# MLA preparation: the cached token tile passes through the chain of stages as the third instead of the tenth

**Profiler page.** How to read it: one execution, slowest core, us unless ns; L and a number is a source line. 1 busy time by engine, 2 the same in 40 slices (tenths; PEclk the granted TensorE clock), 3 DMA queues, 4 the chain that set the end, 5 groups by cost and what they waited for, 6 DMA issues and landing times. The chain is left out here.

```text
span 2398.3 us, 36438 instructions
## 1 busy us (share of the span) xinstructions
PE 2247.9 (94%) x14536; PEld 1586.7 (66%) x14536; DVE 1292.0 (54%) x2418; ACT 943.5 (39%) x1939; POOL 307.9 (13%) x458
## 2 busy tenths in 40 slices
PE   6999999899999998989999999999999999889898
PEld 4656865685567776864866577657854777768657
DVE  3642764564656465583546247555545654855732
ACT  2422113553255265483224221135521652745721
POOL 0410001000100013022324000010011000220323
PEclk9999999999999999999999999999999999999999
DMA  7600100100010000113276001001001100002022
GB/s 237 247 36 29 57 18 1 55 2 15 17 63 2 4 5 7 37 37 133 79 255 224 29 1 57 19 17 39 1 15 38 42 1 8 1 7 72 2 88 88
DMA packets 75039, 124.93 MB, mean 52 GB/s; under 512 B 25778, under 2 KB 38962, under 8 KB 73332
## 3 DMA queue, kind: packets, MB, share of 16 engines
q1 hardware_dynamic: 73816, 121.64, 14.7%
q10 hardware_dynamic: 1056, 0.96, 0.2%
HBM read 105.38 MB, written 17.20 MB: 51 GB/s over the span
## 5 line engine op out<-in xcount | busy, mean ns | idle before, releaser
L666 PE MATMUL psum<-arena 128*32 128x128 f32 (+9 forms) x9392 | 1483.4, 389 | 54.2 <-ACT arena L1322 11.9
L666 PEld LDWEIGHTS psum<-arena 128*32 128x32 f32 (+3 forms) x9392 | 921.6, 150 | 541.6 <-issue 408.1
L670 PE MATMUL psum<-ident,arena 128*128 128x128 f32 (+1 forms) x2248 | 333.4, 278 | 67.7 <-ACT arena L1586 31.4
L1767 DVE TENSOR_TENSOR arena<-arena 128x32 f32<-128x32 f32 (+10 forms) x686 | 307.7, 494 | 111.3 <-ACT arena L1462 42.6
L670 PEld LDWEIGHTS psum<-ident,arena 128*128 128x128 f32 (+1 forms) x2248 | 251.6, 140 | 153.8 <-issue 103.5
L666 PE MATMUL psum<-k_parts,q_parts 96*128 96x384 f32 (+2 forms) x1000 | 267.3, 362 | 17.2 <-ACT arena L1497 6.0
L2061 DVE TENSOR_REDUCE st<-psum 128x1 f32<-128x1152 f32 (+1 forms) x144 | 177.9, 1236 | 52.4 <-PE psum L666 52.1
L2156 DVE TENSOR_REDUCE st<-psum 128x1 f32<-128x1152 f32 (+1 forms) x144 | 174.6, 1236 | 51.9 <-PE psum L666 51.4
L666 PEld LDWEIGHTS psum<-k_parts,q_parts 96*128 96x128 f32 (+1 forms) x1000 | 168.4, 190 | 35.3 <-issue 16.9
L1497 ACT ACTIVATE arena<-psum,st 128x1152 f32<-128x1152 f32 (+1 forms) x144 | 162.5, 1128 | 51.0 <-DVE st L2061 43.5
L1767 DVE TENSOR_TENSOR arena<-psum,arena 128x512 f32<-128x512 f32 (+2 forms) x104 | 57.1, 564 | 227.6 <-PE psum L666 227.6
(11 more groups left out here) (149 smaller groups left out, 1704.4 us busy)
## 6 DMA issues: line engine op xcount, KB each, us to landing
arena<-in_ada_w SPq DMA_DIRECT2D x12, 2048.0 KB, 9.1
arena<-in_w_in SPq DMA_DIRECT2D x10, 2048.0 KB, 8.8
arena<-in_x SPq DMA_DIRECT2D x18, 512.0 KB, 5.7
out_xs<-arena SPq DMA_DIRECT2D x18, 512.0 KB, 2.6
arena<-out_xs SPq DMA_DIRECT2D x18, 512.0 KB, 5.7
arena<-in_w_out SPq DMA_DIRECT2D x4, 2048.0 KB, 7.8
spectrum_kept<-arena SPq DMA_DIRECT2D x2, 2304.0 KB, 8.4
arena<-spectrum_kept SPq DMA_DIRECT2D x2, 2304.0 KB, 8.9
```

The source lines that it names most:

```text
L666: return nc.tensor.matmul(out, lhsT, rhs, start=start, stop=stop)
L670: return nc.tensor.transpose(out, src, ident[0:n, 0:n])
L1767: return nc.vector.tensor_tensor(out, a, b, op)
```

**Timings so far.**

- time, median of 3 runs: 2400.47 us (2398.37 to 2400.97)
- profiled execution, its own time: 2400.11 us
- its span in the trace: 2398.3 us
- TensorE matmul (PE) busy: 2247.9 us, 94%
- VectorE (DVE) busy: 1292.0 us, 54%
- ScalarE (ACT) busy: 943.5 us, 39%
- GpSimd (POOL) busy: 307.9 us, 13%

**Reference program.**

```python
q_mla = (rmsnorm(m_cq, lp['mla_q_norm']) @ lp['mla_wq_b']).reshape(b, n, MLA_HEADS, MLA_NOPE + MLA_ROPE)
ckv = rmsnorm(m_ckv, lp['mla_kv_norm'])
...
k_ckv, k_kr = concat([cache, latent], axis=1)         # sample tokens: 128 cached keys in front
kv = (k_ckv @ lp['mla_wkv_b']).reshape(b, -1, MLA_HEADS, MLA_NOPE + MLA_V)
k_mla = jnp.concatenate([kv[..., :MLA_NOPE], broadcast(k_kr)], axis=-1)
o_mla = mha_blocks(concat([q_nope, q_rope]), k_mla, kv[..., MLA_NOPE:])
```

**Modification.** A tuple `MLA_ORDER` = (0, 1, 9, 2, 3, 4, 5, 6, 7, 8) gives the order in which tiles enter the pipeline, and `MLA_PREVIOUS` the tile ahead of each. All five streams go by it: the cached tile (9) enters as the third. A step in which the cached tile would be projected has no projection. The tiles still use the two halves of the buffers by their own number, and the waits for the tile ahead go by `MLA_PREVIOUS`. One wait is added ahead of the attention, for the prompt tile's keys.

```diff
--- before.py
+++ after.py
@@ -135,6 +135,8 @@
 XN = (TI, TI + D, TI + 2 * D, TI + 3 * D, A_DEC, A_DEC + D)
 RING = len(XN)
 XR, GR, YN = B2, B2 + 3 * D, B2 + 5 * D
+MLA_ORDER = (0, 1, TT) + tuple(range(2, TT))
+MLA_PREVIOUS = dict(zip(MLA_ORDER[1:], MLA_ORDER))
 NARENA = max(ATT_END, HY_END + GW)
 
 PAIRS = {"mla": ((0, 1), (2, 3)), "gqa": ((0, 1), (2, 3)), "diff0": ((0, 1),), "diff1": ((0, 1),)}
@@ -1212,18 +1214,19 @@
                     if i == 0:
                         project("mla", "proj", 1, "mla", 0, 416, K.next())
                     if 1 <= i <= TT + 1:
-                        mla_latent(i - 1)
-                    if 1 < i < TT:
-                        project("mla", "proj", i, "mla", 0, 416, K.next())
+                        mla_latent(MLA_ORDER[i - 1])
+                    if 1 < i <= TT and MLA_ORDER[i] < TT:
+                        project("mla", "proj", MLA_ORDER[i], "mla", 0, 416, K.next())
                     if 2 <= i <= TT + 2:
-                        mla_turn(i - 2)
+                        mla_turn(MLA_ORDER[i - 2])
                     if i == 1:
                         pe.wait_ge(*S.at("mla_params"))
                     if 1 <= i <= TT + 1:
-                        mla_expand(i - 1)
+                        mla_expand(MLA_ORDER[i - 1])
 
                 pe.wait_ge(*K.emptied(("qT", NT)))
                 pe.wait_ge(*K.emptied(("kT", TT)))
+                pe.wait_ge(*K.emptied(("kT", NT)))
                 K.restart(AHEAD["gqa"])
                 attention("mla")
                 stage_end(pe)
@@ -1634,23 +1637,25 @@
                     nc.scalar.copy(at(VV + PROMPT * GW, GW), B(job, GW)).then_inc(*K.drained(job))
 
                 for i in range(TT + 3):
-                    if i < TT:
-                        job, z = ("proj", "mla", i), ZB + (i % 2) * WC
+                    if i <= TT and MLA_ORDER[i] < TT:
+                        t = MLA_ORDER[i]
+                        job, z = ("proj", "mla", t), ZB + (t % 2) * WC
                         act.wait_ge(*K.full(job))
-                        if i >= 2:
-
-                            act.wait_ge(*K.full(("cT", i - 2)))
-                            act.wait_ge(*S.at("k_rope_spread", i - 2))
+                        if t >= 2:
+
+                            act.wait_ge(*K.full(("cT", t - 2)))
+                            act.wait_ge(*S.at("k_rope_spread", t - 2))
                         nc.scalar.copy(at(z, 416), B(job, 416)).then_inc(*K.drained(job))
                         act.wait_ge(*K.emptied(job))
-                        if i >= 1:
-
-                            act.wait_ge(*S.at("latent_squares", i - 1))
-                        nc.scalar.activation(at(SQ_MLA, GW), at(z, GW), ACT.Square, accum_out=st[:, 4 * (i % 2):4 * (i % 2) + 1])
+                        if t >= 1:
+
+                            act.wait_ge(*S.at("latent_squares", t - 1))
+                        nc.scalar.activation(at(SQ_MLA, GW), at(z, GW), ACT.Square, accum_out=st[:, 4 * (t % 2):4 * (t % 2) + 1])
                         nc.scalar.activation(at(SQ_MLA + GW, P), at(z + GW, P), ACT.Square,
-                                             accum_out=st[:, 4 * (i % 2) + 1:4 * (i % 2) + 2]).then_inc(*S.up("latent_squares", i))
-                    if 2 <= i <= TT + 1:
-                        job, t = ("qT", i - 2), i - 2
+                                             accum_out=st[:, 4 * (t % 2) + 1:4 * (t % 2) + 2]).then_inc(*S.up("latent_squares", t))
+                    if 2 <= i <= TT + 2:
+                        t = MLA_ORDER[i - 2]
+                        job = ("qT", t)
                         if t < TT:
                             act.wait_ge(*K.full(job))
                             if t == 0:
@@ -1659,7 +1664,7 @@
                                           B(job, parts=96).rearrange("p (h n) -> p h n", h=MLA_HEADS),
                                           DK["mla"] ** -0.5).then_inc(*S.up("q_high", t))
                     if 1 <= i <= TT + 1:
-                        t = i - 1
+                        t = MLA_ORDER[i - 1]
                         if t < TT:
                             job = ("q", t)
                             act.wait_ge(*K.full(job))
@@ -1668,14 +1673,15 @@
                             nc.scalar.copy(at(QS, 384), B(job, 384)).then_inc(*K.drained(job))
                         job = ("kv", t)
                         act.wait_ge(*K.full(job))
-                        if t >= 1:
-                            act.wait_ge(*K.full(("kT", t - 1)))
+                        if t in MLA_PREVIOUS:
+                            act.wait_ge(*K.full(("kT", MLA_PREVIOUS[t])))
                         kt = CACHE if t == TT else key_tile(t)
                         kv = B(job).rearrange("p (h n) -> p h n", h=MLA_HEADS)
                         nc.scalar.copy(at(VV + kt * GW, MLA_HEADS, 64), kv[:, :, 64:128])
                         nc.scalar.copy(at(QS + 384, MLA_HEADS, 96)[:, :, 0:64], kv[:, :, 0:64]).then_inc(*K.drained(job))
                     if 2 <= i <= TT + 2:
-                        job, t = ("kT", i - 2), i - 2
+                        t = MLA_ORDER[i - 2]
+                        job = ("kT", t)
                         kt = CACHE if t == TT else key_tile(t)
                         act.wait_ge(*K.full(job))
                         nc.scalar.copy(k_parts[0:96, :, kt * P:(kt + 1) * P],
@@ -2204,9 +2210,9 @@
                 def latent_turned(t):
                     job = ("cT", t)
                     v.wait_ge(*K.full(job))
-                    if t >= 1:
-
-                        v.wait_ge(*K.full(("kv", t - 1)))
+                    if t in MLA_PREVIOUS:
+
+                        v.wait_ge(*K.full(("kv", MLA_PREVIOUS[t])))
                     if t == TT:
                         nc.vector.tensor_copy(at(CT + 2 * P, P), B(job)[:, 2 * P:3 * P]).then_inc(*K.drained(job))
                         return
@@ -2216,25 +2222,24 @@
                     last.then_inc(*K.drained(job))
 
                 for i in range(TT + 3):
-                    if 1 <= i <= TT:
-                        latent_turned(i - 1)
-                    if i < TT:
-                        c, z = 4 * (i % 2), ZB + (i % 2) * WC
-                        v.wait_ge(*S.at("latent_squares", i))
-                        rstd(("latent", i), (st[:, c:c + 1], 256), (st[:, c + 1:c + 2], P))
+                    if 1 <= i <= TT + 1:
+                        latent_turned(MLA_ORDER[i - 1])
+                    if i <= TT and MLA_ORDER[i] < TT:
+                        t = MLA_ORDER[i]
+                        c, z = 4 * (t % 2), ZB + (t % 2) * WC
+                        v.wait_ge(*S.at("latent_squares", t))
+                        rstd(("latent", t), (st[:, c:c + 1], 256), (st[:, c + 1:c + 2], P))
                         link(nc.vector.tensor_scalar(at(z, GW), at(z, GW), st[:, c:c + 1], None, ALU.mult))
                         link(nc.vector.tensor_scalar(at(z + GW, P), at(z + GW, P), st[:, c + 1:c + 2], None, ALU.mult),
-                             "latent", i)
-                        if i < NT:
-                            rope(at(z + 384, 1, 32), 1, 32, i, ("k_roped", i), ROPE_MLA, ROT_MLA)
+                             "latent", t)
+                        if t < NT:
+                            rope(at(z + 384, 1, 32), 1, 32, t, ("k_roped", t), ROPE_MLA, ROT_MLA)
                         else:
                             tt(at(CKVOUT, P), at(z + GW, P), at(KVGAIN, P), ALU.mult).then_inc(*S.up("state_ready", "mla"))
-                    if i == TT:
+                    if i <= TT and MLA_ORDER[i] == TT:
                         nc.vector.memset(st[:, 73:74], 0.0).then_inc(*S.up("latent", TT))
-                    if i == TT + 1:
-                        latent_turned(TT)
                     if 2 <= i <= TT + 2:
-                        t = i - 2
+                        t = MLA_ORDER[i - 2]
                         job = ("kT", t)
                         kt = CACHE if t == TT else key_tile(t)
                         if t < TT:
@@ -2248,8 +2253,8 @@
                         ks = slice(kt * P, (kt + 1) * P)
                         tt(k_low[0:96, :, ks], B(job, parts=96).rearrange("p (h n) -> p h n", h=MLA_HEADS),
                            k_parts[0:96, :, ks].bitcast(F32), ALU.subtract).then_inc(*K.drained(job))
-                    if 1 <= i <= TT:
-                        t = i - 1
+                    if 1 <= i <= TT + 1 and MLA_ORDER[i - 1] < TT:
+                        t = MLA_ORDER[i - 1]
                         v.wait_ge(*K.emptied(("q", t)))
                         if t < NT:
                             rope(at(QS, MLA_HEADS, 96)[:, :, 64:96], MLA_HEADS, 32, t, ("q_roped", t), ROPE_MLA, ROT_MLA)
@@ -2476,16 +2481,16 @@
 
                 nc.gpsimd.tensor_copy(at(OT, 2 * TOK), at(SG_MLA, 2 * TOK)).then_inc(*S.up("mla_gate_moved"))
                 pool.wait_ge(*S.at("mla_params"))
-                for t in range(TT + 1):
```

(7 more changed lines are left out.)

**After the run.** About level: a run takes 0.35% more time than it did.

The changed kernel takes 2408.64 us (median of 6 runs, 2404.36 to 2410.21) against 2399.28 us before (6 runs, 2398.37 to 2400.97): 9.4 us more, a ratio of 1.0035 with a 95% interval of 1.0022 to 1.0048. The profiled execution took 2410.21 us by its own time, with a span of 2408.4 us.

What follows compares the result with a forecast made beforehand. TensorE, almost without a gap in the preparation, was taken to set the end by its stream's order. 4.6 - 2.0 = 2.6 us in each of two layers, 5.2 in all, gave 2405.7 us, range 2402.0 to 2408.5.

Steps and rivals of the forecast that it cites:

- Point one: Preparation, step behind token 1's flips: without its projection, token 2's projection starts near 367.2 instead of 362.56, 4.6 us late.
- Point two: Later preparation steps: TensorE waits for the token's own chain, so no slack wins the 4.6 us back.
- Point three: End of preparation: prompt's keys follow its queries directly, first score near 1624.5 instead of 1626.51, a gain of 2.0 us.
- Point four: Layer 0's last expansion (3.88 us against 2.31): if the shifted drain keeps full clock, 1.6 us return, giving 2404.1 us.

**Why the prediction was right in its direction and short by almost half.**

Forecast were 5.2 us more in all, 2.6 in each of two layers; 9.4 us were measured (ratio 1.0035, interval 1.0022 to 1.0048). The range reached to 2408.5 us, and the measured 2408.64 lies 0.1 above it; no term of the forecast added time beyond its 2405.7, so that the result came this near to the range is luck.

**The main cause of the measured 9.4 us is twofold: the new order costs 2.3 us a layer by itself, 4.7 in all, and TensorE's clock is at its lower level for longer at the end of the preparation than before, which costs 4.2 us more.** With small idle-time matmuls in TensorE's waits at the end of the preparation, and nothing else changed, the changed kernel took 2401.26 us, 3.3 more than the kernel before measured beside it (2398.0) instead of 9.4. Of these 6.1 us, 5.6 stand in the two layers' preparation (85.43 to 83.94 and 85.41 to 83.96 us) and attention (126.82 to 125.50 and 127.13 to 125.79). What stays, 83.9 us of preparation against 81.6 in the kernel before with the same matmuls, is the order: 2.3 us in each layer. The sum: 4.7 for the order and 5.6 for the clock, less 1.4 that the kernel before lost to the clock in layer 0 itself (83.06 us of preparation, 81.62 with the matmuls), make 8.9 of the 9.06 us by which the two stages grew in the profiled executions. Of the 4.2 net for the clock, 2.7 stand in the attention and 1.5 in the preparation of layer 1.

**Point one, the late projection: right, 4.29 us for 4.6.** The prediction let the step behind token 1's flips (transposes on TensorE) lose its projection, so that a wait for token 0's rotated queries, its turn (the flips of its queries and keys), token 1's expansion and the cached tile's flip stand bare ahead of the next projection. That is what the trace shows. The 0.3 too much lie in the terms: the sum added their full durations, 1.04, 2.31 and an estimated 0.3, but from start to start they take 0.92, 2.23 and 0.11 us, 0.39 less, while the turn started 1.36 us behind the flips and not 1.30. The cached tile's expansion behind it took 1.02 us and not the 0.5 of the prediction, which cost nothing, since TensorE waits there for the next latent.

**Point two, no slack to win it back: right.** The steps behind it take 9.30 us, as before. The tile that brings the next latent has to run through copy, squares, inverse root and scaling, and TensorE waits for it (1.43 us, then 0.57), however short its own turn is.

**Point three, the shorter drain: right in size.** The prediction let the prompt's keys follow its queries directly, with one subtraction of the keys instead of two ahead of the attention. From the prompt tile's last turn to the first score it takes 2.80 us instead of 4.80, the forecast 2.0 less. Together, 4.29 - 2.0 = 2.3 us, which is what the preparation shows at full clock.

**Point four, the clock: this step failed.** The prediction took the clock only as something that could come back: layer 0's last expansion before ran partly at the lower level (3.88 us instead of 2.31), and a shifted drain might keep it. It put at nothing what the new drain might lose. The measured price is the 4.2 us above. The drain keeps three waits, 2.18, 1.96 and 1.72 us in layer 0 (the last 1.54 in layer 1), and the granted clock is at its lower level (1.2 of 2.4 GHz) for much of the time: means of 0.74 and 0.72 in the drain, 0.62 and 0.65 in the first 6.8 us of the attention. Before it was 0.85 and 1.00 in the drain and 1.00 in the attention.

It falls at two places. One is new in both layers and costs 2.7 us: behind the prompt's last turn, where the cached tile's expansion (1.02 us) and four flips used to stand and now only a wait of 1.72 us (1.54 in layer 1) is left. From there the lower level goes on into the attention, whose first scores take 0.52 us instead of 0.33. The other is the prompt's expansion, 4.10 and 4.06 us instead of 2.40, behind the wait of 2.18. The kernel before had it there in layer 0 (3.88 us) and not in layer 1 (2.40), behind a turn of the same size and waits of 2.19 and 2.18 us. The 1.5 us that it costs in layer 1 are therefore measured, but that the change causes them is not shown.

That filled waits hold the clock is shown: with the idle-time matmuls of 256 columns it was 1.00 in all these stretches, in both layers, and the expansion took 2.40. Whether the length of a wait counts, or the work that is left between two waits, no run separates. That transfers of weights do it is ruled out: they had a DMA share of 1.03 while the matmuls ran at full rate, and none was under way while the slow scores ran. The Trainium skill says in "TensorE: Matmul & The Clock Gate", Part 1, that the slow state is the default and activity releases it; this trace agrees: in layer 0 the scores run without a gap from 445.66 us on, and from 450.87 they take 0.34 us instead of 0.52.

**What a first theory got wrong.** The cost of the front looked like one that goes away if only the projections stay in their old steps. With that order the kernel took 2408.36 us, no less, and its preparation 85.5 and 85.6 us: the step without a projection then stands at the end, where the turn waits 3.65 us for VectorE. There are nine projections for ten tiles, and in both places tried nothing hides the chain of the tenth step. Before, it stood in the drain, where TensorE waits anyway. Counted in layer 0, TensorE waited 6.3 us in the drain before (2.19, 1.85, 0.74 and 1.49); after, 5.9 in the drain and 2.9 in front of it.

**What stays open.** The two kernels with the small idle-time matmuls differ by 4.7 us in the preparation of their traces, but only by 1.7 in their medians. Between runs of the same mean granted clock they differ by 4.4 us (0.991) and 5.7 us (0.992, one run of the kernel before), so the rest is clock that the kernel before loses elsewhere, in the profiled pair near 930 us; why there was not followed up. And the clock at single places is known from one trace of each kernel, not from every run.

**What to carry to other kernels.**

A tile that lacks the long stage of a pipeline, here the projection, hides no latency; put it where the engine waits anyway, here the drain, not into the middle, where its step stands bare. When work is taken out of a drain, price the clock as well: here the lower level reached into the next stage and cost 1.3 us of each attention. And before two medians are compared, look at the granted clock of the single runs: here it hid 3 of 4.7 us.

**What the runs showed of the hardware.**

- With three waits of 1.5 to 2.2 us, none of them long, the clock fell in the drain of both layers, and TensorE ran on at half rate in the attention although it worked there without a gap: in both layers 13 or more of its first score matmuls took 0.52 us.
- A wait's length alone does not tell: in the kernel before, the same turn behind a wait of 2.19 us in layer 0 was followed by an expansion of 3.88 us, behind one of 2.18 us in layer 1 by one of 2.40.
- Four matmuls of 256 columns (1.89 us) in the first two waits and three in the last held it at 1.00 in both layers, although waits of 0.45, 0.23 and 0.63 us were left.
- A float32 matmul of 512 columns stands in the trace as two instructions and takes 0.86 us (3.44 us for four, 436.69 - 433.25), so that a filler sized by one instruction of 0.43 us is twice too long: the kernel before took 7.4 us more with it.
